# Gate sums in column groups, single-pass state spreading and a reordered head loop in a two-layer trunk

## The edit

Three parts are changed together.

- Gates: the gate weights are padded to 32 columns and become the stationary operand. Chunk k writes to the 32-partition group k mod 4, over the 520 tokens in two halves, behind the second tile of the projection; ScalarE copies the four partial sums, and ten small products with a folding matrix add the groups and turn them behind the fourth tile.
- `outa`: the two rows are split into a float32r high part and remainder on 64 partitions and spread by one float32r product each, in bank pairs that alternate; update k follows tile k, one per tile, and the last is behind the last remainder of the norm. GpSimd takes the first three sums of squares between its decays. The stores of the two states and the waits for them come later.
- Ends of the head loop: the scores of head 0 are issued among the last query steps, those of head 1 among the products for the sample queries, and the exponentials of head 0 go ahead of the copies of those. At the end the first two tiles of `outc` are issued in parts, as their inputs come, between the last steps for the sample tokens.

```diff
@@ -54,8 +54,15 @@
-UPDATES = [(0,), (1,), (2,), (3,), (4,), (5,), (6, 7), ()]
+SELECT = (4, 6)
...
@@ -450,14 +460,18 @@
-            def sum_squares(n):
-                pool.wait_ge(s('ssq_mm'), n)
-                pool.wait_ge(s('sq_ready'), KD * n + 1)
-                pool.tensor_copy(sqsum[:, :], sq[:, 0, :]).then_inc(s('sq_added'), 1)
-                for k in range(1, KD - 1):
-                    pool.wait_ge(s('sq_ready'), KD * n + k + 1)
+            def add_square(n, k):
+                pool.wait_ge(s('sq_ready'), KD * n + k + 1)
+                if k == 0:
+                    pool.wait_ge(s('ssq_mm'), n)
+                    pool.tensor_copy(sqsum[:, :], sq[:, 0, :]).then_inc(s('sq_added'), 1)
+                else:
                     pool.wait_ge(s('sq_added'), (KD - 1) * n + k)
                     pool.tensor_tensor(sqsum[:, :], sqsum[:, :], sq[:, k % 2, :], ALU.add).then_inc(s('sq_added'), 1)
+
+            def sum_squares(n, first=0):
+                for k in range(first, KD - 1):
+                    add_square(n, k)
 
             pool.memset(raw[:, 0, 0:3], 0.0)
@@ -493,9 +507,11 @@
+                    add_square(1, b // 2 - 1)
+            sum_squares(1, 3)
             pool.dma_start(O['conv_s'][:, :, 2], convout_s[:, :, :]).then_inc(s('out_stored'), 16)
             pool.dma_start(O['conv_s'][:, :, 0:2], prev[:, :, 1:3]).then_inc(s('out_stored'), 16)
-            sum_squares(1)
             pool.wait_ge(s('hid_ready'), KF)
             pool.dma_start(rope, A['rope']).then_inc(g_loaded, 16)
@@ -599,21 +615,34 @@
+                if n == 1:
+                    pe.wait_ge(s('sel_taken'), NS - 1)
+                    pe.wait_ge(s('hsel_taken'), NS - 1)
                 pe.wait_ge(s('sq_added'), (KD - 1) * (n + 1))
                 both(4, const('ones_d'), sqsum, True, False)
                 pe.wait_ge(s('sq_ready'), KD * (n + 1))
                 both(4, const('ones_d'), sq[:, 1, :], False, True).then_inc(s('ssq_mm'), 1)
 
 
-            split_gemm('proj', xnh, xnl, 0, 1, norm=0)
-
-            pe.wait_ge(s('gprep_ready'), 1)
-            pe.wait_ge(s('rinv_ready'), 1)
+            def gate_sums(i, u):
+
+                if u != 1:
+                    return
+                pe.wait_ge(s('gprep_ready'), 1)
+                pe.wait_ge(s('rinv_ready'), 1)
+                for half in range(2):
+                    for k in range(KD):
+                        g = k % 4
+                        ins = mm(PS[32 * g:32 * g + 32, 4 + half, 0:HALF], wgate[:, k, :],
+                                 xres[:, k, half * HALF:(half + 1) * HALF], k < 4, k >= 4)
+                ins.then_inc(s('gates_mm'), 1)
+            split_gemm('proj', xnh, xnl, 0, 1, norm=0, after=gate_sums)
+
+            pe.wait_ge(s('gact_ready'), 1)
+            pe.wait_ge(s('gprep_ready'), 2)
             for t in range(5):
-                for k in range(KD):
-                    toks = slice(t * 128, min((t + 1) * 128, TOK))
-                    mm(PS[0:toks.stop - toks.start, 6, t * NGATE:(t + 1) * NGATE], xres[:, k, toks], wgate[:, k, :],
-                       k == 0, k == KD - 1)
+                toks = slice(t * 128, min((t + 1) * 128, TOK))
+                mm(PS[0:toks.stop - toks.start, 6, t * NGATE:(t + 1) * NGATE], gsum[:, toks], gsel[:, 0:NGATE])
                 ins = mm(PS[0:toks.stop - toks.start, 6, 5 * NGATE + t:5 * NGATE + t + 1], sqsum[:, toks], ident[:, 0:1])
             ins.then_inc(s('gates_mm'), 1)
@@ -856,14 +885,17 @@
             def spread_rows(k):
 
-                for b in UPDATES[k]:
-                    if b == 0:
-                        pe.wait_ge(s('s_ready'), NCH)
-                        pe.wait_ge(s('row_ready'), 2)
-                    pe.wait_ge(s('sel_taken'), b)
-                    mm(PS[:, 6, :], ident[0:8, b:b + 1].broadcast_to([8, 128]), vrow[0:8, :]).then_inc(s('sel_mm'), 1)
-                    pe.wait_ge(s('hsel_taken'), b)
-                    mm(PS[:, 7, :], ident[0:8, b:b + 1].broadcast_to([8, 128]), xrow[0:8, :]).then_inc(s('hsel_mm'), 1)
+                b, bank = k, SELECT[k % 2]
+                one = idr[0:64, b:b + 1].broadcast_to([64, 128])
+                if b == 0:
+                    pe.wait_ge(s('s_ready'), NCH)
+                    pe.wait_ge(s('row_split'), 2)
+                if b >= 2:
+                    pe.wait_ge(s('sel_taken'), b - 1)
+                mm(PS[:, bank, :], one, vrow[:, :]).then_inc(s('sel_mm'), 1)
+                if b >= 2:
+                    pe.wait_ge(s('hsel_taken'), b - 1)
+                mm(PS[:, bank + 1, :], one, xrow[:, :]).then_inc(s('hsel_mm'), 1)
             for i in range(2):
...
@@ -995,13 +1027,31 @@
+            def bank(h, e):
+                return 3 * (h % 2) + e
+
+            def score_part(h, e):
+
+                q, b, first = ((3, 0, 0), (0, 1, 0), (2, 1, 128), (1, 2, 0))[e]
+                w = (q + 1) * 128
+                ins = mm(PS[:, bank(h, b), first:first + w], qhat[0:QH, h, q * 128:(q + 1) * 128], khat[0:QH, h, 0:w])
+                if e != 1:
+                    ins.then_inc(s('s_mm'), 1)
+
...
+            pe.wait_ge(s('k_ready'), 1)
+            pe.wait_ge(tile_taken[0], TBASE['outc'])
+            score_part(0, 0)
             query_squares(2)
+            score_part(0, 1)
+            score_part(0, 2)
+            pe.wait_ge(tile_taken[1], TBASE['outc'])
+            score_part(0, 3)
             pe.wait_ge(s('rinv_ready'), R_Q + 1)
...
@@ -1067,6 +1105,8 @@
+                    if m % 2 == 0:
+                        score_part(1, m // 2)
                     for k in range(2):
                         e = (k * 8 + m) * 2 * NS
...
@@ -1120,18 +1160,30 @@
+            def out_half(u, half, chunks):
+
+                pe.wait_ge(s('w_split'), FBASE['outc'] + u + 1)
+                hs_ = slice(half * HALF, (half + 1) * HALF)
+                for k in chunks:
+                    pe.wait_ge(s('mix_split'), MIXED + (KD + 1 if half else k + 1))
+                    o, ks = PS[:, 2 * u + half, 0:HALF], slice(k * 128, (k + 1) * 128)
+                    mm(o, outhc[u][:, ks], mixhc[:, k, hs_], k == 0, False)
+                    mm(o, outhc[u][:, ks], mixlc[:, k, hs_], False, False)
+                    ins = mm(o, outlc[u][:, ks], mixhc[:, k, hs_], False, k == KD - 1)
+                return ins
+
                 n = i - 1
                 if NUNIT // 2 <= n < NUNIT:
                     turn_unit(n)
-                if i < MH:
+                if i == 0:
+                    sample_queries()
+                elif 2 <= i < MH:
                     scores(i)
                 if 1 <= i <= MH:
                     turn_probs(i - 1)
-                if i == 0:
+                if i == 1:
                     pe.wait_ge(s('gk_ready'), 2)
-                    sample_queries()
...
+                    if i == MH:
+                        out_half(0, 0, range(0, 4))
                 elif i >= 3:
@@ -1147,21 +1201,27 @@
-                if rnd:
-                    pe.wait_ge(s('ctx_ready'), rnd)
                 for k in range(2):
-                    ins = pe.transpose(PS[:, 7, k * 128:(k + 1) * 128], ctxn[rnd][:, k * 128:(k + 1) * 128], ident)
+                    at_ = rnd * 256 + k * 128
+                    ins = pe.transpose(PS[:, 7, at_:at_ + 128], ctxn[rnd][:, k * 128:(k + 1) * 128], ident)
                 ins.then_inc(s('sample_mm'), 1)
+            out_half(0, 0, range(4, 6))
+            out_half(1, 0, range(0, 4))
             pe.wait_ge(g_loaded, 16 * (len(SMALLS) + 5))
             pe.wait_ge(s('snew_ready'), 3)
             for m in range(MH // 2):
+                if m == 4:
+                    out_half(1, 0, range(4, 6))
                 for k in range(2):
                     ins = mm(PS[:, 4, m * 16:(m + 1) * 16], wuv[:, k, m * 128:(m + 1) * 128],
                              ctxt[:, k, 2 * m:2 * m + 2, :].rearrange("p h b -> p (h b)"), k == 0, k == 1)
             ins.then_inc(s('sample_mm'), 1)
-            pe.wait_ge(s('mix_split'), MIXED + KD + 1)
-            for i in range(2):
-                split_gemm('outc', mixhc, mixlc, i, i + 1)
+            for u in range(2):
+                out_half(u, 0, range(6, KD))
+            for u in range(2):
+                out_half(u, 1, range(KD)).then_inc(gemm_ready[u], 1)
+            split_gemm('outc', mixhc, mixlc, 0, 1, units=(2, 3))
+            split_gemm('outc', mixhc, mixlc, 1, 2)
             split_gemm('gu1', xnh, xnl, norm=3)
             pe.wait_ge(s('hid_ready'), KF + sum(DOWN[:2]))
             split_gemm('dn1', hidh, hidl)
@@ -1202,19 +1262,20 @@
-                    if k == KD - 1:
-                        if l == 0:
-                            act.wait_ge(s('sel_taken'), NS)
-                            act.dma_start(O['s_gdn'], s0).then_inc(s('big_stored'), 16)
-                            act.wait_ge(s('hsel_taken'), NS)
-                            act.dma_start(O['s_ssm'], h0).then_inc(s('big_stored'), 16)
```

(120 more changed lines are left out.)

63 lines of the change are left out of this document (33 added, 30 removed).

## The computation

```python
def hybrid_layer(x, S0, gconv0, h0, sconv0, chunk, norm_g, w_in, ...):
    proj = rms_norm(x, norm_g) @ w_in
    g_qkv, g_z, g_a, g_b, s_z, s_xbc, s_dt = jnp.split(proj, ...)
    ...
    # per token: S = a S + beta k (v - k^T a S)^T ; h = exp(dt A) h + dt x B^T
    mix = jnp.concatenate([o.reshape(B, T, GDN_VW), y], axis=-1).astype(x.dtype) @ w_out
    return x + mix, (S, gdn_conv, h, ssm_conv)

def mla_layer(x, pos, past, ...):
    ...
    o = causal_block_attention(q, k, v)            # prompt, 16 heads
    # sample tokens: scores against cached latent rows, softmax, ctx, then
    o = jnp.einsum('bthc,chv->bthv', ctx, w_uv)
    return x + o.reshape(B, T, MLA_HEADS * V_HEAD).astype(x.dtype) @ w_out, rows

def swiglu_ffn(x, norm_g, w_gate_up, w_down):
    gate, up = jnp.split(rms_norm(x, norm_g) @ w_gate_up, 2, axis=-1)
    return x + (jax.nn.silu(gate) * up) @ w_down
```

## Baseline

| | before |
|---|---|
| median of 3 runs | 1562.09 us (1559.18 to 1562.7) |
| profiled execution, its own time | 1566.82 us |
| its span | 1565.1 us |
| PE busy | 1504.4 us (96%) |
| DVE, ACT, POOL busy | 753.3, 593.6, 161.0 us |
| chain that ended last: PE, DVE, issue | 85%, 6%, 4% |
| granted TensorE clock, 40 to 80 us | 0.79 |
| granted TensorE clock, 960 to 1000 and 1000 to 1040 us | 0.86, 0.84 |
| granted TensorE clock, 1120 to 1160 us | 0.83 |

### Profiler output for the unedited kernel

How to read it: one execution, slowest core, us unless ns; L and a number is a source line. 1 busy time by engine, 2 the same in 40 slices (tenths; PEclk the granted TensorE clock), 3 DMA queues, 4 the chain that set the end, 5 groups by cost and what they waited for, 6 DMA issues and landing times.

```text
span 1565.1 us, 29154 instructions
## 1 busy us (share of the span) xinstructions
PE 1504.4 (96%) x11822; PEld 1400.9 (90%) x11822; DVE 753.3 (48%) x1277; ACT 593.6 (38%) x905; POOL 161.0 (10%) x194
## 2 busy tenths in 40 slices
PE   7999988889899999999999999999899999999999
PEld 7999988878779999999999967655699999999998
DVE  7578465677654444443233327355434444443222
ACT  5344532334224434432222364366434344342111
POOL 1000022211710000000010000352020000000000
PEclk9799999999979999999999999699899999999999
DMA  6123100003342233223322421364422322322322
GB/s 220 55 80 94 60 23 28 28 28 132 105 162 82 94 94 94 85 90 103 99 85 88 120 76 36 105 175 152 135 82 82 94 94 83 93 92 88 97 88 78
DMA packets 47983, 144.58 MB, mean 92 GB/s; under 512 B 6848, under 2 KB 16160, under 8 KB 46752
## 3 DMA queue, kind: packets, MB, share of 16 engines
q1 hardware_dynamic: 41472, 118.57, 24.6%
q0 software_dynamic: 6144, 20.73, 4.4%
q10 hardware_dynamic: 288, 4.19, 0.7%
HBM read 134.66 MB, written 7.76 MB: 91 GB/s over the span
## 4 chain that ended last, share of the span: by engine, by line
PE 85%; DVE 6%; issue 4%; ACT 2%; POOL 2%; DMA 1%; DVEq 0%; ACTq 0%; POOLq 0%
PE PS L543 83%; DVE arena L1730 1%; PE PS L1038 1%; POOL arena L494 1%; DMA arena<-in_s_ssm 1%; POOL arena L493 1%; DVE arena L1876 1%; ACT wsplit L1196 0%; DVE arena L1725 0%; DVE arena L1720 0%; DVE arena L1918 0%; DVE wsplit L1641 0%; ACT arena L1539 0%; DMA gains<-in_gains 0%; DVE arena L1899 0%
## 5 line engine op out<-in xcount | busy, mean ns | idle before, releaser
L543 PE MATMUL PS<-xnh,wsplit 128*128 128x260 f32 x3904 | 637.8, 285 | 14.1 <-DVE wsplit L1641 11.5
L543 PEld LDWEIGHTS PS<-xnh,wsplit 128*128 128x128 f32 x3904 | 541.4, 190 | 15.7 <-DVE wsplit L1641 11.9
L543 PE MATMUL PS<-xnl,wsplit 128*128 128x260 f32 x1952 | 394.8, 284 | 0.0
L1196 ACT ACTIVATE wsplit<-wring 128x1024 fp32r<-128x1024 f32 x176 | 182.8, 1040 | 450.9 <-PE PS L543 444.0
L1641 DVE TENSOR_TENSOR wsplit<-wring,wsplit 128x1024 fp32r<-128x1024 f32 x176 | 210.9, 1200 | 215.2 <-ACT wsplit L1196 215.1
L543 PEld LDWEIGHTS PS<-xnl,wsplit 128*128 128x128 f32 x1952 | 302.4, 190 | 0.0
L543 PE MATMUL PS<-hidh,wsplit 128*128 128x260 f32 x1408 | 226.6, 283 | 0.0
L543 PEld LDWEIGHTS PS<-hidh,wsplit 128*128 128x128 f32 x1408 | 192.9, 188 | 0.0
L543 PE MATMUL PS<-arena 128*128 128x128 f32 (+9 forms) x1104 | 179.1, 332 | 13.5 <-DVE arena L1876 7.7
L543 PEld LDWEIGHTS PS<-arena 128*128 128x128 f32 (+2 forms) x1104 | 140.2, 198 | 51.4 <-issue 33.6
L543 PE MATMUL PS<-hidl,wsplit 128*128 128x260 f32 x704 | 141.2, 282 | 0.0
(11 more groups left out here) (390 smaller groups left out, 1693.5 us busy)
## 6 DMA issues: line engine op xcount, KB each, us to landing
wring<-in_w_gu SPq DMA_DIRECT2D x88, 512.0 KB, 3.6
wring<-in_w_dn SPq DMA_DIRECT2D x32, 512.0 KB, 3.5
wring<-in_w_proj SPq DMA_DIRECT2D x28, 512.0 KB, 3.6
wring<-in_w_dn SPq DMA_DIRECT2D x16, 384.0 KB, 3.1
wring<-in_w_outa SPq DMA_DIRECT2D x8, 512.0 KB, 3.6
wring<-in_w_inc SPq DMA_DIRECT2D x8, 512.0 KB, 3.6
wring<-in_w_uq SPq DMA_DIRECT2D x8, 512.0 KB, 4.8
wring<-in_w_outc SPq DMA_DIRECT2D x8, 512.0 KB, 4.4
```

The source lines that it names most:

```text
L543: return pe.matmul(out, lhsT, rhs, start=start, stop=stop)
L1196: act.activation(dst[:, 0:w], wring[u][:, 0:w], ACT.Copy).then_inc(s('w_hi'), 1)
```

## On the chip

The kernel now needs 2.4% less time.

The changed kernel takes 1524.25 us (median of 4 runs, 1523.58 to 1525.59) against 1561.47 us before: the ratio is 0.9764, with a 95% interval of 0.9747 to 0.9781, which is 36.8 us less (34.2 to 39.5). The profiled execution took 1525.59 us, with a span of 1523.9 us. The two spans differ by 41.2 us, more than the medians do, because the profiled execution of the kernel before (1566.82 us) lay some 5 us over its median.

The account below looks back on a forecast made before the run. The prediction took TensorE to bound the kernel nearly everywhere. Its terms, 11 us (gates), 20 us (`outa`) and 11 us (head loop), sum to 42 us, of which 40 were kept, giving 1522 us, range 1507 to 1540 us.

Parts of the forecast that it names:

- Gates, 11 us forecast: Gate products and the projection behind them: about 10 us saved, and 1 to 2 us more where the clock no longer falls.
- column groups to run side by side: Gates: sixteen products take 1.9 us if four column groups run side by side, taken as likely, against 7.7 us one after another.
- The 1.2 us: Gates: ten small products, at the 0.12 us of the first gate rows, add 1.2 us.
- `outa`, 20 us forecast: Output projection with its state updates: 12 us from cheaper spreads and 8 us from waits, clock and the shared tile.
- The spreads: `outa`: a pair as float32r takes some 0.5 us instead of 1.98 us, 1.5 us saved eight times, 12 us.
- The waits and the slow clock: `outa`: the 3.16 us wait, the slow clock behind it and two updates sharing one tile at the end, 8 us together.
- VectorE stays just short of TensorE's pace: `outa`: VectorE gets two small splits and still stays just short of TensorE's pace.
- Head loop, 11 us forecast: Both ends of the head loop: outc products moved into gaps at its end, scores issued ahead at its start, 11 us.
- Its end: Head loop's end: 48 outc products of 0.12 us fill gaps, 6 us, with 2 us for the clock and shorter waits.
- Its start: Head loop's start: scores issued ahead give about 3 us.
- Handed on, 2 us forecast: Whole kernel: of the 42 us sum, 40 us are kept, the rest allowed for what the stages hand on.

## Afterwards

### Why the prediction was right, and where its sizes were off

The forecast was 1522 us (1507 to 1540): 11 us from the gates, 20 us from the output projection `outa` and 11 us from the head loop, less 2 us handed on. Measured were 1524.25 us. The direction, the total and `outa` as the largest part came out. Several terms were mis-sized, and the total came so close in part because the misses offset each other: made alone, the gates gave 2.6 us less than forecast and `outa` 1.7 us more.

**The main cause.** The largest part of the gain is the output projection with its state updates. Made alone on the kernel before, it took 1536.02 us against 1561.03 us, 21.7 us less by the ratio (14.5 to 28.7); the gates alone gave 8.4 us and the ends of the head loop alone 10.1 us. In the traces the stage fell from 76.0 to 52.9 us. Two things make it: TensorE does less there, and it no longer waits. In the kernel before, GpSimd took the first square for the norm only behind its last decay of the states; ScalarE stood 10.20 us for it, the next weight block and VectorE's state update came late, and TensorE's spread waited 3.16 us. With the spread products put back to plain float32 in the changed kernel and nothing else touched, the stage took 10.1 us longer without any idle time. With the sums of squares put back behind all of GpSimd's decays, TensorE waited 4.57 us once and ran at half pace behind it, and the stage took 6.9 us longer. With the old schedule of the updates, it took 10.3 us longer.

**Gates, 11 us forecast.** The forecast took the column groups to run side by side, with sixteen products in 1.9 us and ten small products behind them in 1.2 us. They took 1.90 and 1.94 us. The 1.2 us came from the pace of a row of sixteen instructions, 0.12 us each; but a plain float32 product is two instructions, so the row held eight products at 0.23 us each, and ten of them would have been 2.3 us. Between the traces the next stage began 10.7 us sooner. Alone the part gave 8.4 us (5.8 to 11.1), somewhat less. The reason is in the traces: the old gate products run in part at half clock (sixteen instructions took 1.85 us first and 3.57 us later), and how many of them do differs from one execution to the next. With the old gate code they held TensorE for 13.7 us in the kernel before, 12.5 us in the kernel with only `outa` changed and 10.7 us in the one with only the head loop changed. The single trace from which the forecast priced them (13.8 us) was the dearest of the three.

**`outa`, 20 us forecast, 23.2 us between the traces.** The spreads were priced at 0.5 us a pair, by the pace of the products beside them, which saves 12 us. A pair took 0.66 us, and undoing the change of type cost 10.1 us. The waits and the slow clock were put at 8 us, and some 13 us (23.2 less 10.1) remain for them between the traces: the stage's idle time went from 5.0 us to zero and its granted clock from 0.89 to 1.00. This term, too, hangs on the execution. In the kernel with only the gates changed, where `outa` is as before, GpSimd's decays ended sooner, the long wait (3.16 us in the kernel before) did not come at all, and the stage took 71.1 us; with only the head loop changed that wait was 4.04 us and the stage took 74.9 us. By these traces the stage gained 18 to 23 us. The forecast that VectorE stays just short of TensorE's pace held: it is busy 49.19 of 52.90 us.

**Head loop, 11 us forecast.** Alone the part gave 10.1 us (6.2 to 14.2). Its end was put at 8 us and gave 6.5 between the traces: 3.6 us of idle time went, and TensorE's products took 2.9 us less. The part of `outc` that was moved does fill the gaps, and the small products between fell from 6.99 us at half clock to two blocks of 1.85 us at full clock; behind them the clock falls for 3.3 us all the same. Its start was put at 3 us, and the two traces differ by 2.95 us, but that agreement is luck. TensorE's idle time there fell by 0.9 us, and this holds in every trace: 4.2 us in all three with the old code, 3.3 us in all five with the new. The rest is the clock, which differs more between executions of one code than this: the stretch took 87.7 to 94.1 us with the old code and 89.4 to 94.4 us with the new.

**Handed on, 2 us forecast.** The trace of the changed kernel shows 2.1 us lost between the feed-forward block and the queries, most of it as a slow clock behind a wait of 2.57 us that both kernels have. That this matches the forecast is luck. In all seven kernels other than the one before, TensorE runs at half pace behind this wait, also in the one where only the head loop, further on, was changed; only the trace of the kernel before kept full pace, and its stretch took 469.6 us. The two other kernels with the old `outa` took 471.1 us for it, and the five with the new one 471.5 to 471.6 us, so at most 0.5 us is handed on here. By the timed runs the three parts alone give 40.2 us and all together 36.8 us (34.2 to 39.5); whether the difference is real, their intervals leave open.

### What to carry to other kernels

A wait on an engine that runs at its limit can cost twice, once as idle time and once as the slow products behind it (here 4.57 us of idle time made a stage 6.9 us longer); price both, and look for the wait in the order in which a helper engine does its work, as in the sums of squares that stood behind all decays here. Where a product only copies rows over partitions, splitting the rows into a high part and a remainder and doing it in one float32r product took 0.66 us a pair in place of 1.9. Changes to different stages of one queue can be priced and tried one by one (40.2 us singly, 36.8 us together), but pieces within a stage cannot be added: in `outa` they gave 27.3 us undone singly, and 23.2 us together. And before a difference between two traces is put down to a change, look at the same stretch in other kernels that share its code.

### What was unexpected on the chip

The same code met a different clock from one execution to the next. Three kernels with the old gate code show this in the stretch from 40 to 60 us (windows view; the third number from the right is the granted clock): the kernel before, the one with only the output projection changed, and the one with only the head loop changed.

```profile
40.00:60.00 20.00, 20.00 (x120) 19.96 (x121) 6.75 (x24) 2.84 (x6) 0.00 (x0) 0.57 0.10 27
```

```profile
40.00:60.00 20.00, 20.00 (x134) 19.96 (x134) 7.19 (x25) 4.71 (x10) 0.00 (x0) 0.66 0.10 28
```

```profile
40.00:60.00 20.00, 20.00 (x148) 19.96 (x148) 8.03 (x26) 5.37 (x10) 0.00 (x0) 0.74 0.09 28
```

In the same 20 us TensorE issued 120, 134 and 148 instructions. The products in question are small, 16 columns each, and in part run at the lower of TensorE's two clock levels (1.2 and 2.4 GHz). The Trainium skill, "TensorE: Matmul & The Clock Gate", Part 1 (the HAM clock gate), says of the start of a kernel that the number of slow products varies from run to run; here the same shows some 40 us into the kernel.

Other stretches show it as well. All eight kernels of this case (before, changed, and six that make or undo a part) give for the stretches of the first table, in us:

| stretch | with its code as before | with its code as changed |
|---|---|---|
| start to `outa` | 386.7, 383.8, 382.4 | 376.0, 375.5, 374.7, 374.0, 374.0 |
| `outa` to the feed-forward block | 76.0, 74.9, 71.1 | 52.9, 52.9 |
| feed-forward block to the queries, by the code of `outa` | 471.1, 471.1, 469.6 | 471.6, 471.6, 471.6, 471.6, 471.5 |
| queries to the first root spread | 94.1, 94.0, 87.7 | 94.4, 94.3, 91.0, 91.0, 89.4 |
| from there to the end | 539.3, 538.9, 537.1 | 532.4, 532.3, 532.2, 530.8, 529.2 |

The three kernels with one piece of `outa` undone are left out of the second row. The first, second and last stretches are shorter in every changed kernel; the third and fourth show no gain or loss that one trace could price, and a single trace prices a part no better than to some microseconds. The gain of the head loop is therefore taken from the timed runs with that part alone.
